# A retention stage whose modulation blocks arrive in halves, and block products whose loop is entered one step later

## The chip, the cores and the metric

The kernel runs on one core of a Trainium2 chip. The metric is the device time of one execution in microseconds. Before the change the median of 3 runs is 2062.81 us (2061.7 to 2069.7). The engines are TensorE (PE), VectorE (DVE), ScalarE (ACT), GpSimd (POOL) and SyncE (SP), which issues every load.

## The reference

Two transformer-like blocks are computed on 512 rows of width 1024 in float32. The part that matters here is the first block:

```python
c_act = jax.nn.silu(c)
mod = jnp.einsum('bd,de->be', c_act, w_ada[l]) + b_ada[l]
shift1, scale1, gate1, shift2, scale2, gate2 = jnp.split(mod, N_MOD, axis=-1)
hmix = modulate(rmsnorm(x, g_norm1[l]), shift1, scale1)
proj = jnp.einsum('bsd,de->bse', hmix, w_in[l])
sb_q, sb_k, sb_v, r_q, r_k, r_v, r_g, br = jnp.split(proj, IN_SPLITS, axis=-1)
...
o_ret = retention(rq, rk, rv)               # 4 heads, q and k 256 wide, v 512
o_ret = jax.nn.silu(r_g) * head_rmsnorm(o_ret)
...
hffn = modulate(rmsnorm(x, g_norm2[l]), shift2, scale2)
a, u = jnp.split(jnp.einsum('bsd,df->bsf', hffn, w_ffn_in[l]), 2, axis=-1)
x = x + gate2[:, None, :] * jnp.einsum('bsf,fd->bsd', jax.nn.silu(a) * u, w_ffn_out[l])
```

`mod` is a product of one row with a 1024 by 6144 matrix. Its first two sixths (shift1, scale1) are computed at the kernel's start; the other four sixths (gate1, shift2, scale2, gate2) are computed during the four retention heads, one a head.

## The kernel before, in words

**Weights and precision.** Every float32 product is three products of split operands: high times high, high times low, low times high. Weights come in units of 128 x 1024 numbers (512 KB). SP loads a unit into one of four `raw` buffers, ScalarE writes its rounded high part `w_hi` (`split_hi`, line 649), GpSimd the rest `w_lo` (`split_lo`, line 577), and PE multiplies. SP may load unit u when GpSimd has split u-4 (semaphore `lo_ready`); ScalarE may split u when PE has used u-4 (`unit_used`). SP's instructions run strictly in the order in which they are written, so whatever SP waits for also holds back every load behind it. An `own` in the code signals a semaphore from an instruction and then waits for it, a `next` waits for one more count of it, a `skip` counts without a wait.

**A retention head** (loop over 4, SP from line 535, ScalarE from 795, VectorE from 1543, PE from 2641) uses 16 units, u0 to u0+15. PE makes q (units 0, 1) and k (2, 3), which VectorE rotates out of PSUM (`rotate`, lines 1522 to 1530), the values in token order (4 to 7), a gate tile (8), the scores (line 2653), a gate tile (9), the value products (line 2663), gate tiles (10, 11), the sum over the modulation, and the projection (12 to 15). The scores need the rotated q and k, and `rv`, the values that ScalarE copies from PSUM after `split_hi` of unit 10. The value products need `rsc`, the scores times the decay table, which VectorE makes (line 1557).

**Modulation in a head.** The head's part of `w_ada` comes in eight blocks of 128 x 1024 through one buffer, `ada1`. For each, VectorE multiplies the block by one number of `c_act` for each partition and adds it to `adac` (`ada_steps`, line 1399; line 1398 for the first block, which only multiplies). VectorE does two steps after rotating q, six after rotating k, and then `rsc`. SP issues block 0 ahead of the load of unit 3, and blocks 1 to 7 ahead of units 6 to 12. Block m waits until `ada_used` shows that the m blocks of this head before it were used: `ada_used` is 16 when the heads begin (the first two sixths of `mod` count 2 for each of its 8 parts), and 8 are added in a head. PE waits for all eight before it sums `adac` over the partitions.

**Block products.** The 22 tiles of the FFN's input product are made in pairs (gate and value part). Two are computed plainly, the other 20 with a scheme of seven half-size products that saves one of eight (`product`, lines 2757 to 2759). A block takes two units. For each, VectorE and ScalarE make four sums of weight blocks (`first_sums`, `last_sums`, lines 1676 to 1686) and split them (`sum_low`, line 1690; ScalarE `two_sums_hi`, `last_sum_hi`), and combine PE's partial results: ScalarE copies the first (`first_product`) into `tn[:, 0]`; VectorE adds (`middle`, lines 1746 to 1749), which frees two half banks that PE waits for (`bank_free`); VectorE completes the gate part (`whole`), ScalarE applies silu (`fast_gate`), VectorE multiplies (`hidden`, line 1698). The work on block n and the sums for the weights of block n+2 alternate in one loop body for two blocks. Ahead of the loop stand the operands' own splits, the sums for the first two blocks, and `hidden(1)` of the second plain tile, whose gate part ScalarE leaves in `gate_t[:, 0]`, which is the same memory as `tn[:, 0]`.

Of the kernel before, what the change touches and what calls it, by code (L numbers as in the profile page):

```python
# [36 lines left out]
ALU = mybir.AluOpType  # L37
# [6 lines left out]
T = 512  # L44
# [111 lines left out]
FAST = 2  # L156
DOWN_AT = (("acc", 0), ("acc", 1), ("aux", 3), ("aux", 4), ("aux", 2), ("aux", 0), ("aux", 1), ("aux", 5))
# [54 lines left out]
def build_program(nc, dram):  # L212
    ctx = ExitStack()
    with ctx:
# [211 lines left out]
        def sem(name):  # L426
# [9 lines left out]
            "ada0_loaded0", "ada0_loaded1", "ada0_loaded2", "ada0_loaded3", "ada1_loaded", "ada_used",  # L436
# [45 lines left out]
        def _(sp_):  # L482
# [52 lines left out]
            with sp_.Fori(0, RET_H) as i:  # L535
                for j in range(16):
                    if j == 3 or 6 <= j < 13:

                        n = At(2 * KT + max(j - 5, 0), i, 8)
                        sp_.wait_ge(S["ada_used"], n.val())  # L540
                        sp_.dma_start(ada1[:], dram["ada"][bass.ds((n + -2 * KT).val(), 1), :, :]
                                      .rearrange("a p n -> (a p) n")).then_inc(S["ada1_loaded"], 16)
                    load(At(U0["ret"] + j, i, 16))
                    if j == 3:

                        sp_.wait_ge(S["decay_free"], i + 1)
                        sp_.dma_start(decay[:], dram["tables"][:, bass.ds(i * T + 2 * T, T)]
                                      ).then_inc(S["decay_loaded"], 16)
# [95 lines left out]
        def _(act):  # L644
# [276 lines left out]
            def gate_tile(src):  # L921
                own["gate_ready"].own(f(gate_t[:, 0, :], src, ACT.Silu))

            act.wait_ge(unit_used, ff0 + 1)
            gate_tile(bank(At(0)))
# [16 lines left out]
            gate_tile(aux[:, 0:T])  # L942
            split_hi(At(ff0 + 6))
            own["sum_split"].next(5)
            copy_block(At(ff0 + 7))
            split_diff(At(ff0 + 7))
            two_sums_hi(1, None)
            last_sum_hi(1)

# [9 lines left out]

            with loop(act, (FT - FAST) // 2 - 1, [(own["sum_made"], 2), (own["logits_ready"], 2), (own["gate_ready"], 2),  # L960
                                                  (own["tile_done"], 8), (own["oraw_ready"], 4), (own["sum_hi"], 2),
                                                  (own["sum_split"], 2), (own["pair_made"], 2), (own["pair_hi"], 2)]) as i:
                for n in range(2):
                    u = At(ff0 + 2 * FAST + 4 + 2 * n, i, 4)
                    first_product(n)
                    own["sum_split"].next()
                    copy_block(u + 1)
                    split_hi(u)
                    fast_gate(n)
                    split_diff(u + 1)  # L970
                    two_sums_hi(n, At(done + 4 * n + 4, i, 8))
                    last_sum_hi(n)

# [10 lines left out]
            first_product(0)  # L984
# [362 lines left out]
        def _(dve):  # L1347
# [46 lines left out]
            def ada(w, dst, k):  # L1394

                c = c_act[:, k:k + 1]
                if k == 0:
                    return V.tensor_scalar(dst[:], w, c, None, ALU.mult)
                return V.scalar_tensor_tensor(dst[:], w, c, dst[:], ALU.mult, ALU.add)  # L1399
# [112 lines left out]
            def ada_steps(n):  # L1512
                for _ in range(n):
                    k = own["ada1_loaded"].at.c // 16 % KT
                    own["ada1_loaded"].next(16)
                    own["ada_used"].own(ada(ada1[:], adac, k))
# [26 lines left out]
            with loop(dve, RET_H, [(own["recip_ready"], 1), (own["rs_ready"], 1), (step, 10 + 3 + 6 + 1 + 1 + 16), (own["qk_rot"], 2), (own["ada_used"], 8), (own["ada1_loaded"], 16 * KT),  # L1543
# [135 lines left out]
            def last_sums(u, again=True):  # L1679

                a, b = raw[u.slot(RING)], raw[(u + 1).slot(RING)]
                s2 = sums12[:, T:2 * T]
                own["sum_made"].own(V.tensor_tensor(b[:, 0:T], b[:, T:2 * T], s2, ALU.subtract))
                if again:
                    own["pair_split"].next()
                own["pair_made"].own(V.tensor_tensor(sum4, a[:, T:2 * T], s2, ALU.subtract))
# [40 lines left out]
            operand_low(t_lo[:, 2, :, :], x21, t_hi[:, 2, :, :], 4)  # L1727
            own["sum_hi"].skip(2)
            sum_low(0)
            operand_low(x_lo[:, 0:HALF_K, h1], x12, x_hi[:, 0:HALF_K, h1], 5)  # L1730
            own["sum_hi"].skip(2)
            dve.wait_ge(unit_used, ff0 + 4)
            hidden(1, aux[:, 5 * T:6 * T], gate_t[:, 0, :])
            first_sums(At(ff0 + 6))
            last_sums(At(ff0 + 6))
            sum_low(1)

# [21 lines left out]

            with loop(dve, (FT - FAST) // 2 - 1, [(step, 6), (own["oraw_ready"], 4), (own["sum_made"], 2), (own["pair_split"], 2),  # L1760
# [3 lines left out]
                for n in range(2):  # L1764
                    u = At(ff0 + 2 * FAST + 4 + 2 * n, i, 4)
                    middle(n, i * 2 + (FAST + n))
# [4 lines left out]
                    sum_low(n)  # L1771

# [4 lines left out]
            middle(0, FT - 2)  # L1777
# [565 lines left out]
        def _(pe):  # L2343
# [297 lines left out]
            with loop(pe, RET_H, [(own["qk_rot"], 2), (own["rv_ready"], 4), (own["rsc_ready"], 1), (own["sq_ready"], 1), (own["recip_ready"], 1),  # L2641
                                  (own["ada_used"], 8), (own["tile_split"], 4)]) as i:
# [26 lines left out]
                own["ada_used"].next(KT)  # L2669
# [825 lines left out]
```

## Time and profile before

| what | value |
|---|---|
| median of 3 runs | 2062.81 us |
| profiled execution | 2065.78 us |
| its span, first to last instruction | 2064.0 us |
| mean granted TensorE clock | 0.994 of 2.4 GHz |
| PE busy | 2018.4 us, 98% |
| VectorE, ScalarE, GpSimd busy | 1044.8, 943.5, 921.0 us |
| weight units loaded | 322 of 512 KB, 3.5 us to landing |
| modulation blocks in retention | 32 of 512 KB, 3.6 us to landing |
| VectorE's idle time before steps 1 to 7 of the heads, for their blocks | 91.0 us |

Engines' busy times overlap and don't add up to the span. "Idle before, and what ended it" says which event an engine was waiting for; idle time of an engine that nobody waits for costs nothing. The profile's first page shows each engine in 40 slices of the span, so one slice is 51.6 us.

### The profile page before, as it was taken

The numbers are of one execution on the slowest core, as the hardware profiler recorded it, in microseconds if no ns is written. First come the engines' busy times: TensorE is split into PE (matmuls) and PEld (weight loads), VectorE is DVE, ScalarE is ACT, GpSimd is POOL, SyncE is SP. The second block draws the span as 40 slices with busy tenths as digits, with TensorE's granted clock in tenths as the row PEclk, the third lists the DMA queues.
The fourth block names the chain that finished last, engine by engine and source line by source line (L and its number), as shares of the span: only waits on it lengthen the run. The fifth ranks groups of instructions, "written<-read, shape, count | busy, mean of one in ns | idle before, by whom it ended". The sixth has DMA issues, their size and how long they took to land.

```text
span 2064.0 us, 31064 instructions
## 1 busy us (share of the span) xinstructions
PE 2018.4 (98%) x11334; PEld 1676.8 (81%) x11334; DVE 1044.8 (51%) x1370; ACT 943.5 (46%) x1191; POOL 921.0 (45%) x430
## 2 busy tenths in 40 slices
PE   9999999999999999999999999988999999999999
PEld 5888878787878788889998887777898778888887
DVE  4354434354545454766664437876671267555312
ACT  4476652323323243545554247668653335444321
POOL 3232233343434344355554436768355134444453
PEclk9999999999999999999999999999999999999999
DMA  8111123424242422223333222210244123233331
GB/s 333 61 63 61 62 77 102 143 91 158 86 163 86 163 87 97 70 95 111 102 102 102 92 92 70 74 62 3 87 139 133 31 82 102 92 98 95 102 102 62
DMA packets 56105, 202.87 MB, mean 98 GB/s; under 512 B 6224, under 2 KB 8400, under 8 KB 54608
## 3 DMA queue, kind: packets, MB, share of 16 engines
q1 hardware_dynamic: 56016, 201.65, 29.4%
q8 instruction: 60, 0.98, 0.2%
q14 instruction: 29, 0.24, 0.0%
HBM read 199.53 MB, written 2.10 MB: 98 GB/s over the span
## 4 chain that ended last, share of the span: by engine, by line
PE 77%; issue 8%; DVE 6%; ACT 4%; POOL 4%; DMA 0%; POOLq 0%; DVEq 0%; ACTq 0%; SPq 0%
PE acc L2359 13%; PE acc L2361 13%; PE acc L2360 13%; PE aux L2359 6%; PE aux L2361 6%; PE aux L2360 6%; PE aux L2757 3%; PE aux L2759 3%; PE aux L2758 3%; POOL w_lo L577 3%; PE acc L2663 2%; PE aux L2561 1%; DVE qkvf L2017 1%; POOL cfy L615 1%; PE aux L2653 1%
## 5 line engine op out<-in xcount | busy, mean ns | idle before, releaser
L577 POOL TENSOR_TENSOR w_lo<-raw,w_hi 128x1024 fp32r<-128x1024 f32 x315 | 772.6, 2457 | 1086.3 <-ACT w_hi L649 1085.4
L649 ACT ACTIVATE w_hi<-raw 128x1024 fp32r<-128x1024 f32 x315 | 333.0, 1061 | 609.3 <-PE acc L2361 287.7
L2359 PE MATMUL acc<-x_hi,w_hi 128*128 128x512 f32 (+1 forms) x1016 | 399.5, 393 | 8.2 <-DVEq L1357 4.0
L2360 PE MATMUL acc<-x_lo,w_hi 128*128 128x512 f32 (+1 forms) x1016 | 392.8, 387 | 0.0
L2361 PE MATMUL acc<-x_hi,w_lo 128*128 128x512 f32 (+1 forms) x1016 | 392.8, 387 | 0.0
L2359 PEld LDWEIGHTS acc<-x_hi,w_hi 128*128 128x128 f32 x1016 | 191.1, 188 | 52.5 <-DVEq L1357 6.0
L2361 PEld LDWEIGHTS acc<-x_hi,w_lo 128*128 128x128 f32 x1016 | 191.2, 188 | 39.5
L2360 PEld LDWEIGHTS acc<-x_lo,w_hi 128*128 128x128 f32 x1016 | 191.4, 188 | 37.2 <-issue 0.5
L1399 DVE SCALAR_TENSOR_TENSOR adac<-ada,c_act,adac 128x1024 f32<-128x1024 f32 x28 | 38.3, 1366 | 91.5 <-DMA ada<-in_ada 91.0
L615 POOL TENSOR_TENSOR cfy<-cfy,tn 128x512 f32<-128x512 f32 x51 | 69.6, 1364 | 22.3 <-ACT tn L649 19.6
L2359 PE MATMUL aux<-x_hi,w_hi 128*128 128x512 f32 x192 | 75.0, 391 | 1.3 <-POOL w_lo L577 1.3
L2360 PE MATMUL aux<-x_lo,w_hi 128*128 128x512 f32 x192 | 74.7, 389 | 0.0
L2361 PE MATMUL aux<-x_hi,w_lo 128*128 128x512 f32 x192 | 74.7, 389 | 0.0
L2359 PE MATMUL aux<-w_hi,x_hi 128*128 128x512 f32 x160 | 63.8, 399 | 0.7 <-DVE x_lo L1429 0.7
L2361 PE MATMUL aux<-w_hi,x_lo 128*128 128x512 f32 x160 | 62.4, 390 | 0.0
L2360 PE MATMUL aux<-w_lo,x_hi 128*128 128x512 f32 x160 | 62.4, 390 | 0.0
L2359 PE MATMUL acc<-g_hi,w_hi 128*128 128x512 f32 (+1 forms) x154 | 58.1, 378 | 0.0
L2361 PE MATMUL acc<-g_hi,w_lo 128*128 128x512 f32 (+1 forms) x154 | 57.9, 376 | 0.0
L2360 PE MATMUL acc<-g_lo,w_hi 128*128 128x512 f32 (+1 forms) x154 | 57.4, 373 | 0.0
L2360 PE MATMUL aux<-h_low,w_hi 128*128 128x512 f32 x132 | 52.5, 397 | 0.0
L2359 PE MATMUL acc<-orh,w_hi 128*128 128x512 f32 x128 | 51.0, 398 | 0.9 <-DVEq L1357 0.9
L2360 PE MATMUL acc<-orl,w_hi 128*128 128x512 f32 x128 | 50.3, 393 | 0.0
(627 smaller groups left out, 4568.3 us busy)
## 6 DMA issues: line engine op xcount, KB each, us to landing
raw<-in_weights SPq DMA_DIRECT2D x322, 512.0 KB, 3.5
ada<-in_ada SPq DMA_DIRECT2D x32, 512.0 KB, 3.6
ada<-in_ada_first SPq DMA_DIRECT2D x8, 1024.0 KB, 12.3
resid<-in_x SPq DMA_DIRECT2D x2, 1024.0 KB, 6.1
out<-resid SPq DMA_DIRECT2D x16, 128.0 KB, 1.8
decay<-in_tables SPq DMA_DIRECT2D x4, 256.0 KB, 3.5
memf<-in_mem SPq DMA_DIRECT2D x1, 1024.0 KB, 5.1
angles<-in_tables SPq DMA_DIRECT2D x1, 512.0 KB, 5.0
```

The lines of the kernel that those rows point to most:

```text
L577: nc.gpsimd.tensor_tensor(lo_home(u), raw[s][:], hi_home(u).bitcast(F32), ALU.subtract).then_inc(lo_ready, 1)
L615: tap_used.own(nc.gpsimd.tensor_tensor(cfy[:, n, :], cfy[:, n, :], product(tap_used.at.c), ALU.add))
L649: return nc.scalar.activation(out, in_, func, **kw)
L1399: return V.scalar_tensor_tensor(dst[:], w, c, dst[:], ALU.mult, ALU.add)
L2017: ins = V.scalar_tensor_tensor(y[:, d:], bank(t)[:, 0:T - d], w, y[:, d:], ALU.mult, ALU.add)
L2359: M(out, a_hi, b_hi, start=first, stop=False)
L2360: M(out, a_hi, b_lo, start=False, stop=False)
L2361: return M(out, a_lo, b_hi, start=False, stop=last)
L2663: m = M(bank(t)[:, j * P:T], rv[:, j, e * P:(e + 1) * P], rsc[:, a:a + w], start=j == 0, stop=j == NB - 1)
L2757: M(out, wh[:, a], hi[:, k, :], start=first and k == 0, stop=False, skip_group_check=True)
L2758: M(out, wh[:, a], lo[:, k, :], start=False, stop=False, skip_group_check=True)
L2759: m = M(out, wl[:, a], hi[:, k, :], start=False, stop=k == HALF_K - 1, skip_group_check=True)
```

## The change

Two independent parts.

1. In a retention head each modulation block is loaded as two transfers of 128 x 512 (256 KB), columns 0 to 511 and 512 to 1023, each with a semaphore of its own (`ada1_loaded`, `ada2_loaded`). The blocks 0 to 7 go out ahead of units 6 to 13. VectorE does each step as two instructions of 512 columns; each counts one `ada_used`, so a head counts 16. SP waits ahead of half h of block m for 16 (the state at the start) + 16 for each head done + 2m + h.
2. In the block products the loops of VectorE and ScalarE are turned: `middle` and `first_product` move from the front of the body to its end, for the next block. The first `middle(0)` stands ahead of the loop, between the third and the fourth sum for units ff0+6 and ff0+7; `hidden(1)` and `sum_low(1)` follow. `gate_tile(1)` writes `gate_t[:, 1]`. The order of `sum_low(0)` and the split of `x_lo` is swapped.

```diff
--- before.py
+++ after.py
+UNIT_HALF = (slice(0, 512), slice(512, 1024))
@@ SP, retention @@
             with sp_.Fori(0, RET_H) as i:
                 for j in range(16):
-                    if j == 3 or 6 <= j < 13:
-
-                        n = At(2 * KT + max(j - 5, 0), i, 8)
-                        sp_.wait_ge(S["ada_used"], n.val())
-                        sp_.dma_start(ada1[:], dram["ada"][bass.ds((n + -2 * KT).val(), 1), :, :]
-                                      .rearrange("a p n -> (a p) n")).then_inc(S["ada1_loaded"], 16)
+                    if 6 <= j < 14:
+                        for h, c in enumerate(UNIT_HALF):
+
+                            n = At(j - 6, i, 8)
+                            sp_.wait_ge(S["ada_used"], At(2 * KT + 2 * (j - 6) + h, i, 16).val())
+                            sp_.dma_start(ada1[:, c], dram["ada"][bass.ds(n.val(), 1), :, c]
+                                          .rearrange("a p n -> (a p) n")).then_inc(S[("ada1_loaded", "ada2_loaded")[h]], 16)
                     load(At(U0["ret"] + j, i, 16))
...
@@ ScalarE, block products @@
-            gate_tile(bank(At(0)))
+            gate_tile(0, bank(At(0)))
...
-            gate_tile(aux[:, 0:T])
+            gate_tile(1, aux[:, 0:T])
             split_hi(At(ff0 + 6))
...
+            own["sum_split"].next(5)
+            copy_block(At(ff0 + 7))
+            first_product(0)
+            split_diff(At(ff0 + 7))
+            two_sums_hi(1, None)
+            last_sum_hi(1)
...
                 for n in range(2):
                     u = At(ff0 + 2 * FAST + 4 + 2 * n, i, 4)
-                    first_product(n)
                     own["sum_split"].next()
...
                     last_sum_hi(n)
+                    first_product(1 - n)
@@ VectorE, retention @@
             def ada_steps(n):
                 for _ in range(n):
                     k = own["ada1_loaded"].at.c // 16 % KT
-                    own["ada1_loaded"].next(16)
-                    own["ada_used"].own(ada(ada1[:], adac, k))
+                    for h, c in zip(("ada1_loaded", "ada2_loaded"), UNIT_HALF):
+                        own[h].next(16)
+                        own["ada_used"].own(ada(ada1[:, c], adac[:, c], k))
@@ VectorE, block products @@
+            operand_low(x_lo[:, 0:HALF_K, h1], x12, x_hi[:, 0:HALF_K, h1], 5)
             own["sum_hi"].skip(2)
             sum_low(0)
-            operand_low(x_lo[:, 0:HALF_K, h1], x12, x_hi[:, 0:HALF_K, h1], 5)
             own["sum_hi"].skip(2)
-            dve.wait_ge(unit_used, ff0 + 4)
-            hidden(1, aux[:, 5 * T:6 * T], gate_t[:, 0, :])
-            first_sums(At(ff0 + 6))
-            last_sums(At(ff0 + 6))
-            sum_low(1)
...
+            first_sums(At(ff0 + 6))
+            third_sum(At(ff0 + 6))
+            middle(0, FAST)
+            fourth_sum(At(ff0 + 6))
+            dve.wait_ge(unit_used, ff0 + 4)
+            hidden(1, aux[:, 5 * T:6 * T], gate_t[:, 1, :])
+            sum_low(1)
...
                 for n in range(2):
                     u = At(ff0 + 2 * FAST + 4 + 2 * n, i, 4)
-                    middle(n, i * 2 + (FAST + n))
                     first_sums(u)
                     whole(n)
                     last_sums(u)
                     hidden(i * 2 + (FAST + n), at_tile(hf, i * 2 + (FAST + n)), fast_banks(n)[0])
                     sum_low(n)
+                    middle(1 - n, i * 2 + (FAST + n + 1))
...
@@ PE, retention @@
-                own["ada_used"].next(KT)
+                own["ada_used"].next(2 * KT)
```

## Rows read from the trace of the kernel before

**Rows 1.** The profile's first page: busy time, and the granted clock in 40 slices.
```profile
PE 2018.4 (98%) x11334; PEld 1676.8 (81%) x11334; DVE 1044.8 (51%) x1370; ACT 943.5 (46%) x1191; POOL 921.0 (45%) x430
PEclk9999999999999999999999999999999999999999
```

**Rows 2.** PE's waits over the span: total, times, longest, in us.
```profile
PE aux L2653 <- ACT rv L649: 3.5, 1, 3.5
```

**Rows 3.** Timeline, VectorE, second head: start, duration, line, op, [idle before].
```profile
456.58 0.75 DVE L1398 TENSOR_SCALAR adac<-ada,c_act 128x1024 f32<-128x1024 f32 x1
461.06 1.28 DVE L1399 SCALAR_TENSOR_TENSOR adac<-ada,c_act,adac 128x1024 f32<-128x1024 f32 x1 [3.73 <-DMA ada<-in_ada]
...
464.83 1.63 DVE L1527 TENSOR_TENSOR rk<-rk,sqt 128x512 f32<-128x512 f32 x1
...
467.33 0.69 DVE L1530 TENSOR_TENSOR rk<-rk,sqt 128x512 f32<-128x512 f32 x1
...
494.98 2.06 DVE L1557 TENSOR_TENSOR rsc<-aux,decay 128x512 f32<-128x512 f32 x4 [0.21 <-DVE adac L1399]
```

**Rows 4.** Timeline, SP's issues in the second head.
```profile
457.51 0.33 SPq L541 DMA_DIRECT2D ada<-in_ada  x1
458.03 0.33 SPq L492 DMA_DIRECT2D raw<-in_weights  x1
...
480.14 0.33 SPq L492 DMA_DIRECT2D raw<-in_weights  x1
```

**Rows 5.** Timeline, ScalarE and GpSimd, second head.
```profile
462.37 1.06 ACT L649 ACTIVATE w_hi<-raw 128x1024 fp32r<-128x1024 f32 x1 [9.09 <-DMA raw<-in_weights]
485.70 2.47 ACT L649 ACTIVATE rv<-aux 128x512 f32<-128x512 f32 x4
...
463.51 2.40 POOL L577 TENSOR_TENSOR w_lo<-raw,w_hi 128x1024 fp32r<-128x1024 f32 x1 [7.62 <-ACT w_hi L649]
```

**Rows 6.** Timeline, PE, first and second head; last a window (span, busy times, clock, DMA).
```profile
383.99 6.21 PE L2653 MATMUL aux<-rq,rk 128*128 128x512 f32 x16 [3.49 <-ACT rv L649]
...
395.53 1.67 PE L2663 MATMUL acc<-rsc,rv 128*128 128x512 f32 x4
...
490.11 4.48 PE L2653 MATMUL aux<-rq,rk 128*128 128x512 f32 x16
...
499.91 2.32 PE L2663 MATMUL acc<-rsc,rv 128*128 128x512 f32 x8
...
383.90:390.20 6.30, 6.21 (x17) 3.64 (x18) 2.25 (x2) 2.98 (x4) 2.43 (x2) 0.73 0.70 228
```

**Rows 7.** Loads to landing, at 336 and 424 us; timeline of VectorE, first head.
```profile
decay<-in_tables SPq DMA_DIRECT2D x1, 256.0 KB, 3.2
...
raw<-in_weights SPq DMA_DIRECT2D x1, 512.0 KB, 3.4
...
346.82 2.67 DVE L1398 TENSOR_SCALAR adac<-ada,c_act 128x1024 f32<-128x1024 f32 x1
```

**Rows 8.** Timeline of the block products: PE, ScalarE, VectorE.
```profile
881.28 0.38 PE L2757 MATMUL aux<-t_hi,wc_hi 128*128 128x256 f32 x1 [2.21 <-DVE x_lo L1694]
888.31 0.39 PE L2757 MATMUL aux<-x_hi,w_hi 128*128 128x256 f32 x1 [2.41 <-DVE tn L1746]
...
881.26 0.60 ACT L649 ACTIVATE acc<-raw 128x512 f32<-128x512 f32 x1 [3.57 <-DVE x_lo L1694]
...
883.46 0.69 DVE L1683 TENSOR_TENSOR raw<-raw,acc 128x512 f32<-128x512 f32 x1
...
887.84 0.42 DVE L1746 TENSOR_TENSOR tn<-tn,aux 128x256 f32<-128x256 f32 x1 [0.31 <-DVE wc_lo L1690]
...
898.78 0.42 DVE L1746 TENSOR_TENSOR tn<-tn,aux 128x256 f32<-128x256 f32 x1 [1.25 <-PE aux L2759]
...
908.72 0.42 DVE L1746 TENSOR_TENSOR tn<-tn,aux 128x256 f32<-128x256 f32 x1 [1.26 <-PE aux L2759]
```

More of the change, by code:

```diff
@@ L435, in build_program @@
             "decay_free", "decay_loaded", "consts_loaded", "x_loaded", "tables_loaded", "consts_ready", "stored",
-            "ada0_loaded0", "ada0_loaded1", "ada0_loaded2", "ada0_loaded3", "ada1_loaded", "ada_used",
+            "ada0_loaded0", "ada0_loaded1", "ada0_loaded2", "ada0_loaded3", "ada1_loaded", "ada2_loaded", "ada_used",
             "ada_rows_done",
@@ L919, in shifted_hi, with gate_tile @@
                     (step if k < HALF_K - 1 else own["sum_hi"]).own(ins)
-            def gate_tile(src):
-                own["gate_ready"].own(f(gate_t[:, 0, :], src, ACT.Silu))
+            def gate_tile(n, src):
+                own["gate_ready"].own(f(gate_t[:, n, :], src, ACT.Silu))
             act.wait_ge(unit_used, ff0 + 1)
-            gate_tile(bank(At(0)))
+            gate_tile(0, bank(At(0)))
             nc.scalar.sem_inc(acc_free[0], 1)
@@ L941, in _ @@
             own["tile_f"].next()
-            gate_tile(aux[:, 0:T])
+            gate_tile(1, aux[:, 0:T])
             split_hi(At(ff0 + 6))
[L944 to L948, printed above, removed]
             def first_product(n):
@@ L982, in down_hi @@
                 own["tile_hi"].own(f(h_high(k), hf[:, k, :]))
-            first_product(0)
             split_hi(At(U0["ff_out"]))
@@ L1397, in ada @@
                 if k == 0:
-                    return V.tensor_scalar(dst[:], w, c, None, ALU.mult)
-                return V.scalar_tensor_tensor(dst[:], w, c, dst[:], ALU.mult, ALU.add)
+                    return V.tensor_scalar(dst, w, c, None, ALU.mult)
+                return V.scalar_tensor_tensor(dst, w, c, dst, ALU.mult, ALU.add)
             def invert():
@@ L1542, in _ @@
             own["tile_done"].skip(PAIRS)
-            with loop(dve, RET_H, [(own["recip_ready"], 1), (own["rs_ready"], 1), (step, 10 + 3 + 6 + 1 + 1 + 16), (own["qk_rot"], 2), (own["ada_used"], 8), (own["ada1_loaded"], 16 * KT),
+            with loop(dve, RET_H, [(own["recip_ready"], 1), (own["rs_ready"], 1), (step, 10 + 3 + 6 + 1 + 1 + 16), (own["qk_rot"], 2), (own["ada_used"], 16), (own["ada1_loaded"], 16 * KT),
+                                   (own["ada2_loaded"], 16 * KT),
                                    (own["rsc_done"], 1), (own["rsc_ready"], 1), (own["decay_free"], 1),
@@ L1679, in last_sums, with third_sum, fourth_sum @@
             def last_sums(u, again=True):
-                a, b = raw[u.slot(RING)], raw[(u + 1).slot(RING)]
-                s2 = sums12[:, T:2 * T]
-                own["sum_made"].own(V.tensor_tensor(b[:, 0:T], b[:, T:2 * T], s2, ALU.subtract))
+                third_sum(u)
+                fourth_sum(u, again)
+            def third_sum(u):
+                b = raw[(u + 1).slot(RING)]
+                own["sum_made"].own(V.tensor_tensor(b[:, 0:T], b[:, T:2 * T], sums12[:, T:2 * T], ALU.subtract))
+            def fourth_sum(u, again=True):
+                a, s2 = raw[u.slot(RING)], sums12[:, T:2 * T]
                 if again:
@@ L1775, in down_low @@
                 own["tile_split"].own(V.tensor_tensor(h_low[:, k, :], hf[:, k, :], h_high(k).bitcast(F32), ALU.subtract))
-            middle(0, FT - 2)
             whole(0)
@@ L2641, in _ @@
             with loop(pe, RET_H, [(own["qk_rot"], 2), (own["rv_ready"], 4), (own["rsc_ready"], 1), (own["sq_ready"], 1), (own["recip_ready"], 1),
-                                  (own["ada_used"], 8), (own["tile_split"], 4)]) as i:
+                                  (own["ada_used"], 16), (own["tile_split"], 4)]) as i:
                 u0, t0 = At(U0["ret"], i, 16), At(t_ret, i, 20)
```

## The prediction

> **What bounds the kernel now.** I read the profile's first page first. TensorE (PE) is busy for 98% of the span and its granted clock is full in every slice [rows 1], so the kernel is bound by TensorE nearly everywhere, and an edit can gain only where TensorE waits. The second view is the list of PE's waits: in the four retention heads (313 to 732 us) there is one wait worth the name, 3.5 us in the first head, for the values `rv` that ScalarE copies [rows 2]. The third is the timeline of the block products, where PE waits twice before their loop, 2.21 and 2.41 us, and never inside it [rows 8]. So the two parts of the change have at most about 3.5 and 4.6 us of waits to remove, plus what the clock costs after them. What they can lose isn't bounded in this way: a wait new to every head counts four times. The fourth view is therefore the timeline of one undisturbed head, the second, engine by engine [rows 3 to 6].
>
> **Modulation blocks, before.** SP's queue carries weights and modulation blocks in one order. Block m goes out when m blocks of the head are used, so the transfers are serial with VectorE's steps, and each weight unit stands behind its block. One turn is 3.55 us from issue to VectorE's start (457.51 to 461.06), 1.28 us of VectorE and 0.18 us until SP issues again (a step ends at 457.33, the issue is at 457.51): 5.0 us [rows 3, 4]. Block 0 was loaded far ahead. The chain ends just in time: VectorE's `rsc`, which follows the eighth step, ends at 497.04 (494.98 + 2.06), and PE wants it for the value products at 499.91 [rows 3, 6]. 2.9 us are spare. `rv` ends at 488.17 and PE wants it at 490.11 [rows 5, 6], 1.9 us spare.
>
> **Modulation blocks, after.** The deciding line is the new wait. Half number q of a head (q = 2m + h) waits for 16 + q uses, and VectorE now counts one use per half. So half 1 of a block isn't issued beside half 0: it waits until VectorE has used half 0, and half 0 of the next block until both are used. The separate semaphores and separate halves of the buffer would allow two transfers in flight; the counts don't. Sixteen serial turns stand where seven stood. Block 0 also moves from ahead of load 3 to ahead of load 6; its half 0 has its count already and is there in time, its half 1 is not.
>
> A half moves 256 KB. VectorE's part halves to about 0.66 us (1.28 for 1024 columns, 0.69 for 512 [rows 3]); the first block's 0.75 becomes 0.4. The transfer doesn't halve. The one 256 KB load that goes out ahead of weights lands in 3.2 us [rows 7], so for half 1, which has a weight unit 0.52 us behind it, I take 3.2. For half 0 with nothing behind it I take 2.85: a unit alone lands in 3.4 [rows 7], less about 0.6 for half the bytes. The ends are 1.8 us (half the 3.55) and 3.55. A turn of two halves is then 3.2 + 2.85 + 2 x (0.66 + 0.18) = 7.7 us against 5.0.
>
> The Trainium skill, DMA: Bandwidth & Descriptors, section on the anatomy of one DMA, gives a fixed part of about 2.0 us and 436 GB/s on top, fitted on another issuing path. It would make an estimate of 2.6 us for a half and 3.2 for a block; the trace has 3.55 for a block, so the fixed part is larger here. By it two halves would come to 6.9 us: also longer than one block.
>
> **A second hindrance, GpSimd.** VectorE's ops on SBUF operands that start while GpSimd's `w_lo` split runs end only after it: the `rk` op at 464.83 takes 1.63 instead of 0.69 and ends 0.55 us after GpSimd's split (463.51 + 2.40 = 465.91) [rows 3, 5]. Before, the split ran in the gap between two modulation steps. After, count from the issue of half 1: weight unit at 0.52; ScalarE's split 3.9 us on (4.34 behind a full block, 458.03 to 462.37 [rows 4, 5], about 3.5 if alone); GpSimd runs from 1.14 to 3.54 after ScalarE's start, so from 5.56 to 7.96. The next half 0 is landed at 3.2 + 0.66 + 0.18 + 2.85 = 6.9, in the midst of it. It ends at 7.96 + 0.55 = 8.51, and the turn becomes 8.69 us. The landing may be off by 1 us either way before this changes.
>
> The Trainium skill, SBUF — State Buffer, section Who interferes with whom, says that a VectorE op with two SBUF inputs and a GpSimd op that reads SBUF exclude each other for a whole instruction, the first to issue winning. The modulation steps 1 to 7 are of this kind, and by the rule as by the row they are held; the turn would be 8.69 us by both.
>
> **The sum for a head.** Block 0's half 0 is used by 456.98 (456.58 + 0.4). Half 1 is issued at 457.15 and used at 460.75; one turn of 8.69 later, its next half held by GpSimd as above, block 1's half 1 goes out at 465.85 and is used at 469.7. The rotation of `rk` follows. It took 5.7 us (462.34 to 468.02 [rows 3]); with its GpSimd wait now longer (the split ends about 473.8) it ends at 475.9. Block 2's half 0 is long there, its half 1 goes out at 476.83. Five turns of 8.69 bring block 7's half 1 to 520.3, used at 524.2. `rsc` takes 2.06: PE starts the value products at 526.5 instead of 499.91, 26.6 us late. Part of this is met earlier: the weight unit ahead of `rv` goes out at 494.7 (480.14 before [rows 4]), `rv` ends about 502.2, and the scores start 12 us late; the rest, 12.6 us, PE waits for `rsc`. After such a wait the scores run slower: in the first head they took 6.21 us after 3.49 us idle, 4.48 without, and the granted clock averaged 0.73 over them, so part of them ran at the lower of its two levels, 1.2 GHz [rows 6]. Behind the first wait this is hidden in the second; on the value products I add the same 1.8 us. A head: 28.4 us. The load queue runs free after the last half, as the ring was full again by then before, so nothing is regained and nothing carried over: heads 2 to 4 cost 85.2 us. In head 1 block 0's step waited for GpSimd (346.82 + 2.67 = 349.49 [rows 7]); a half would end about 349.3, the same chain gives 418.8 against 395.53 [rows 6], 23.3 + 1.8 = 25.1 us, its old wait included. Retention: +110.3 us.
>
> **Block products.** Inside the loop the cyclic order of both engines stays as it is, so the period of 9.94 us (898.78 to 908.72), with VectorE waiting for PE in each, stays. What changes is the way in. The first wait (2.21 us, for `x_lo`) stays: the two ops that PE awaits there only swap places. For the second, PE waited until VectorE's first `middle` (887.84), which came behind `hidden(1)`, all four sums and `sum_low(1)`. It now comes behind the third sum. ScalarE's copy ends at 881.86 with or without `hidden(1)` before it, so the sums keep their times, the third ends at 884.15 [rows 8], and PE needs `middle` at 885.90: the 2.41 us go, with about 1.8 us of slow clock (72 products from 888.31 to 898.78 less 0.2; at 84 in 9.94 they need 8.5). What is late next: fourth sum, `hidden(1)` and `sum_low(1)` now stand between `middle(0)` and the loop, and end about 890.0. The loop's chain (two sums, whole, two sums, hidden, ScalarE's split, sum_low) takes 7.0 us, so `middle(1)` frees its bank at 897.4; PE, which gained, wants it at 895.8. A new wait of about 1.7 us, with 0 to 1.9 us of slow clock behind it; then VectorE has caught up. Net gain 0.6 to 2.5 us; I take 1.5. `gate_tile(1)` writes the other half of `tn` at no cost.
>
> **Total.** The profiled execution took 2065.8 us (2064.0 span and 1.8 around it), 3.0 above the median. 2065.8 + 110.3 - 1.5 = 2175; off the median of 2062.8 it is 2172, which I predict.
>
> **Rivals.**
> (a) The halves are serial, but escape GpSimd: turns of 7.7 us, the rotation at 5.7. The chain ends at 474.5 + 14 x 3.03 = 516.9, the value products start at 519.2, a head costs 21.1 and the first 17.8, total 2062.8 + 81.1 - 1.5 = 2142; with halves of 2.5 us 30 us less (14 x 0.53 x 4), 2112. For it: GpSimd's split starts only 1.3 us before the half lands. Against: that is well inside the 2.4 us.
> (b) The other side: half transfers that go out together and give the weights way sooner. It would take PE waiting for no half at all: 3.5 us and 1.7 of slow scores in the first head go, and the full 4.2 of the block products, 2053. It decides from a turn below 5.0 us, so if a half landed within 1.7 us. Against: SP's counts, and 3.2 in the row.
> (c) The weights' ring and the spare time hide it, within 0.5% (2053 to 2073). Against: 2.9 us are spare, and seven turns outgrow that when one is 0.4 us longer.
> (d) PE's clock stays low for longer after waits of 12 us than after 3.5: another 1.7 to 3 us at eight places, 2186 to 2196.
>
> **Numbers.** The forecast 0.62, (a) 0.22, (b) 0.04, (c) 0.03, (d) 0.09. 0.5% is about what a measurement of this kernel can tell from no change. Faster 0.04, same 0.03, slower 0.93. The range takes the forecast, (a) down to halves of about 2.7 us and the near end of (d): 2122 to 2190.
>
> **What would show it.** In the profile after: SP's second half issued about 0.2 us behind VectorE's step on the first half (if both go out 0.4 us apart, (b)); 16 modulation steps a head in pairs; half 0's steps at 1.5 to 2 us each for the GpSimd wait (0.66 for (a)); two PE waits in each head, at the scores for `rv` and at the value products for VectorE's `rsc`, each about 12 us (7 and 8 for (a)); heads of 133 us instead of 104. In the block products: one wait for `x_lo` as before, the next, if any, one block later and shorter. I am wrong if PE has no wait for `rsc`, or if retention keeps its length.

## The result, and the profile after

The changed kernel takes 2178.82 us, the median of 4 runs (2171.18 to 2180.99); the kernel before took 2062.26 in the same session (2060.84 to 2069.7). The ratio is 1.055, 95% interval 1.0533 to 1.0567: slower by 116.6 us. The prediction was 2172 us, range 2122 to 2190. The profiled execution took 2178.27 us, its span 2176.5.

The profile's first page of the changed kernel, and the list of PE's waits over its span:

```profile
PE 2036.6 (94%) x11334; PEld 1681.4 (77%) x11334; DVE 1083.6 (50%) x1402; ACT 943.6 (43%) x1191; POOL 918.7 (42%) x430
PEclk9999999798897989999999999999999999999999
```
```profile
PE acc L2673 <- DVE rsc L1560: 48.0, 4, 12.8
PE aux L2663 <- ACT rv L651: 47.6, 4, 12.2
...
PE acc L2369 <- POOL w_lo L579: 3.3, 4, 1.2
```

The number of products is the same as in [rows 1]. PE's busy time is 18.2 us longer, and the clock row, full before, has five slices below 9, all within the heads. The two waits of four heads are 95.6 us; before there was the one of 3.5 [rows 2]. Third view, the windows by stage (span, busy times by engine, granted clock, DMA share, GB/s): the second head, then the stretch of the block products that answers to 886 to 930 us before; last that stretch before.

```profile
441.00:574.30 133.30, 107.63 (x459) 84.11 (x459) 59.31 (x65) 30.74 (x37) 38.97 (x16) 0.90 0.28 94
...
1001.30:1045.30 44.00, 42.41 (x359) 42.21 (x358) 30.99 (x46) 24.68 (x34) 28.23 (x15) 1.00 0.37 120
```
```profile
886.00:930.00 44.00, 41.69 (x339) 41.69 (x340) 28.61 (x43) 22.75 (x32) 27.27 (x14) 0.96 0.36 115
```

The second head takes 133.3 us. From one head's value products to the next are 135.5, 134.8 and 134.3 us, where before they lay 104.4 apart. Now the timelines of the second head that answer to [rows 3 to 6]. SP's issues first ("x2" is a pair; the second number is the time from the first issue of the pair to the end of the second):

```profile
502.42 0.33 SPq L493 DMA_DIRECT2D raw<-in_weights  x1
505.42 6.17 SPq L543 DMA_DIRECT2D ada<-in_ada  x2
511.79 0.33 SPq L493 DMA_DIRECT2D raw<-in_weights  x1
515.35 4.86 SPq L543 DMA_DIRECT2D ada<-in_ada  x2
520.40 0.33 SPq L493 DMA_DIRECT2D raw<-in_weights  x1
```

VectorE, ScalarE and GpSimd about the turn at 502 us, and PE's two waits:

```profile
504.50 0.75 DVE L1400 SCALAR_TENSOR_TENSOR adac<-ada,c_act,adac 128x512 f32<-128x512 f32 x1 [2.78 <-DMA ada<-in_ada]
508.44 2.65 DVE L1400 SCALAR_TENSOR_TENSOR adac<-ada,c_act,adac 128x512 f32<-128x512 f32 x1 [3.19 <-DMA ada<-in_ada]
514.42 0.75 DVE L1400 SCALAR_TENSOR_TENSOR adac<-ada,c_act,adac 128x512 f32<-128x512 f32 x1 [3.33 <-DMA ada<-in_ada]
...
550.64 2.07 DVE L1560 TENSOR_TENSOR rsc<-aux,decay 128x512 f32<-128x512 f32 x4 [0.19 <-DVE adac L1400]
...
507.04 1.06 ACT L651 ACTIVATE w_hi<-raw 128x1024 fp32r<-128x1024 f32 x1 [10.89 <-DMA raw<-in_weights]
515.68 1.06 ACT L651 ACTIVATE w_hi<-raw 128x1024 fp32r<-128x1024 f32 x1 [7.58 <-DMA raw<-in_weights]
524.46 1.06 ACT L651 ACTIVATE w_hi<-raw 128x1024 fp32r<-128x1024 f32 x1 [7.72 <-DMA raw<-in_weights]
525.42 2.47 ACT L651 ACTIVATE rv<-aux 128x512 f32<-128x512 f32 x4
...
508.18 2.38 POOL L579 TENSOR_TENSOR w_lo<-raw,w_hi 128x1024 fp32r<-128x1024 f32 x1 [9.56 <-ACT w_hi L651]
...
527.94 6.67 PE L2663 MATMUL aux<-rq,rk 128*128 128x512 f32 x16 [11.60 <-ACT rv L651]
...
552.84 10.48 PE L2673 MATMUL acc<-rsc,rv 128*128 128x512 f32 x32 [12.75 <-DVE rsc L1560]
```

The value products of the first head after, and of the second head before:

```profile
417.36 11.65 PE L2673 MATMUL acc<-rsc,rv 128*128 128x512 f32 x32 [11.05 <-DVE rsc L1560]
```
```profile
499.91 8.79 PE L2663 MATMUL acc<-rsc,rv 128*128 128x512 f32 x32
```

The reader sees the serial chain. A block's half 1 lands (step at 504.50), VectorE uses it for 0.75 us, SP issues half 0 of the next block 0.17 us later (505.42), and the step on that one starts 3.02 us behind the issue, at 508.44. There GpSimd has been in its split since 508.18: the step ends at 511.09, 0.53 us after the split's end at 510.56. SP issues half 1 of this block only then (its weight unit, 0.53 us behind it, is seen at 511.79), and its step starts at 514.42. Two waits of about 12 us stand in the head where none stood, and the value products take 10.48 us in place of 8.79.

In the block products, PE and VectorE, for [rows 8]:

```profile
995.19 0.38 PE L2767 MATMUL aux<-t_hi,wc_hi 128*128 128x256 f32 x1 [0.89 <-DVE wc_lo L1699]
...
998.56 0.39 PE L2767 MATMUL aux<-x_hi,w_hi 128*128 128x256 f32 x1 [0.29 <-DVE tn L1750]
...
PE aux L2767 <- DVE tn L1750: 1.9, 2, 1.6
...
992.65 1.23 DVE L1703 TENSOR_TENSOR x_lo<-hf,x_hi 128x1024 fp32r<-128x1024 f32 x1
993.91 1.23 DVE L1699 TENSOR_TENSOR wc_lo<-acc,wc_hi 128x1024 fp32r<-128x1024 f32 x1
...
993.06 3.05 POOL L579 TENSOR_TENSOR w_lo<-raw,w_hi 128x1024 fp32r<-128x1024 f32 x1 [1.52 <-ACT w_hi L651]
```

The first wait fell from 2.21 us to 0.89, the second from 2.41 to 0.29, and one of 1.6 is new a block later. The lines of the kernel before that answer to the last three, `sum_low(0)` first:

```profile
877.37 1.22 DVE L1690 TENSOR_TENSOR wc_lo<-acc,wc_hi 128x1024 fp32r<-128x1024 f32 x1
878.62 2.60 DVE L1694 TENSOR_TENSOR x_lo<-hf,x_hi 128x1024 fp32r<-128x1024 f32 x1
...
877.77 2.38 POOL L577 TENSOR_TENSOR w_lo<-raw,w_hi 128x1024 fp32r<-128x1024 f32 x1 [1.52 <-ACT w_hi L649]
```

Before, GpSimd started 0.40 us behind `sum_low(0)`, and neither was stretched (1.22 and 2.38 us); it was 0.85 us ahead of `x_lo`, and that took 2.60 us. After, `x_lo` starts 0.41 us ahead of GpSimd, takes 1.23, and GpSimd takes 3.05 instead. From a tile that both traces show at the head of the stage (868.53 before, 983.79 after) to VectorE's third `middle` were 40.2 us, now 35.5: 4.7 us gained.

Retention is therefore +115.3 us in these two traces (983.79 less 868.53), block products are -4.7, and 1.9 us more lie behind them, in small waits and clock; the sum is the 112.5 us between the profiled executions.

### The profile page after: what moved, and what is told of

Read it like the earlier page. It is cut to its first block, busy times and chain, and to the rows that moved or that the text cites. A ratio compares the mean times of both kernels' runs of the same rounds, so it can differ in the third digit from the quotient of the medians.

```text
span 2176.5 us, 31301 instructions
## 1 busy us (share of the span) xinstructions
PE 2036.6 (94%) x11334; PEld 1681.4 (77%) x11334; DVE 1083.6 (50%) x1402; ACT 943.6 (43%) x1191; POOL 918.7 (42%) x430
## 4 chain that ended last, share of the span: by engine, by line
PE 65%; DVE 11%; issue 8%; DMA 8%; POOL 4%; ACT 4%; SPq 0%; DVEq 0%; POOLq 0%; ACTq 0%
PE acc L2369 11%; PE acc L2371 11%; PE acc L2370 11%; DMA ada<-in_ada 7%; PE aux L2369 4%; PE aux L2371 4%; PE aux L2370 4%; DVE adac L1400 3%; PE aux L2767 3%; PE aux L2769 3%; PE aux L2768 3%; POOL w_lo L579 3%; PE acc L2673 2%; PE aux L2571 1%; DVE qkvf L2027 1%
## 5 line engine op out<-in xcount | busy, mean ns | idle before, releaser
L2369 PE MATMUL acc<-x_hi,w_hi 128*128 128x512 f32 (+1 forms) x1016 | 399.8, 394 | 12.2 <-DVEq L1358 4.7
L1400 DVE SCALAR_TENSOR_TENSOR adac<-ada,c_act,adac 128x512 f32<-128x512 f32 x56 | 74.5, 1331 | 159.3 <-DMA ada<-in_ada 158.2
L2673 PE MATMUL acc<-rsc,rv 128*128 128x512 f32 (+3 forms) x128 | 44.2, 512 | 48.0 <-DVE rsc L1560 48.0
L2673 PEld LDWEIGHTS acc<-rsc,rv 128*128 128x128 f32 x128 | 26.4, 226 | 66.7 <-issue 62.3
L2663 PE MATMUL aux<-rq,rk 128*128 128x512 f32 (+3 forms) x64 | 28.2, 609 | 47.6 <-ACT rv L651 47.6
L2663 PEld LDWEIGHTS aux<-rq,rk 128*128 128x128 f32 x64 | 14.5, 255 | 61.3 <-ACT rv L651 49.3
```

The source lines that it names most:

```text
L1400: return V.scalar_tensor_tensor(dst, w, c, dst, ALU.mult, ALU.add)
L2369: M(out, a_hi, b_hi, start=first, stop=False)
L2663: m = M(aux[:, a:a + w], rk[:, k, j * P:(j + 1) * P], rq[:, k, j * P:T], start=k == 0 and j != 3, stop=k == RET_QT - 1, skip_group_check=True)
L2673: m = M(bank(t)[:, j * P:T], rv[:, j, e * P:(e + 1) * P], rsc[:, a:a + w], start=j == 0, stop=j == NB - 1)
```

## The experiments

**Which part does it.** The block products' part alone, and retention's part alone. The first takes the retention edits back; its core:

```diff
-                    if 6 <= j < 14:
-                        for h, c in enumerate(UNIT_HALF):
+                    if j == 3 or 6 <= j < 13:
...
-                    for h, c in zip(("ada1_loaded", "ada2_loaded"), UNIT_HALF):
-                        own[h].next(16)
-                        own["ada_used"].own(ada(ada1[:, c], adac[:, c], k))
+                    own["ada1_loaded"].next(16)
+                    own["ada_used"].own(ada(ada1[:], adac, k))
```

> The block products' part alone (their loops turned, x_lo ahead of sum_low(0), gate_tile in the other half of tn), retention as in the kernel before. In the changed kernel the third middle of the block products starts 35.5 us after the tile at 983.79, before it was 40.2 us after the one at 868.53. Theory: the 4.7 us between them are this part's own and add to the rest, 2062.3 - 4.7 = 2057.6 us. Rival: they come from the different state in which retention leaves the queues and the clock, and this run shows the 1.5 us of the forecast or nothing, 2060.8 to 2062.3.

Measured: 2057.29 us, ratio to before 0.9965 (0.9953 to 0.9977). Faster by 7 us, more than the prediction's 1.5 and more than the 4.7 of the trace. The block products themselves give 4.7 again: from the tile at their head (864.93) to the third `middle` are 35.4 us. But that tile stands 3.6 us earlier than in the kernel before (868.53), although the code ahead of it is the same. PE's waits in this trace:

```profile
PE aux L2764 <- DVE tn L1747: 1.9, 2, 1.6
...
PE aux L2660 <- ACT rv L650: 0.9, 2, 0.5
```

The `rv` wait of the first head, 3.5 us in [rows 2], is 0.5 here. One modulation step of that head differs by 1.9 us, the kernel before first:

```profile
361.43 3.21 DVE L1399 SCALAR_TENSOR_TENSOR adac<-ada,c_act,adac 128x1024 f32<-128x1024 f32 x1
```
```profile
360.92 1.28 DVE L1399 SCALAR_TENSOR_TENSOR adac<-ada,c_act,adac 128x1024 f32<-128x1024 f32 x1
```

Four traces have retention as before. In two this step took 3.2 us and the wait is 3.5 and 4.2 us; in the other two it took 1.28 and the wait is 0.5 and 1.8. Which it is, is chance of the one execution, and the times scatter with it: the kernel before took 2061.05 to 2070.22 us over 22 executions, this run 2056.54 to 2059.97 over 6. The lowest of each are 4.5 us apart, so of the 7 us some 4.5 to 4.7 are the part's own. The second is the change with the block products as before:

> The modulation blocks in halves alone, block products as in the kernel before. Theory: the two parts add, so it loses what the changed kernel lost and 4.7 us more: 2178.8 + 4.7 = 2183.5 us, with two waits of PE of about 12 us in each head. Rival: some of the loss sits in the block products, and the run is under 2179 us.

Measured: 2183.86 us, ratio 1.0579 (1.0563 to 1.0595). Waits of 46.9 us for `rv` and 46.8 for `rsc` over four heads, as in the whole change. It is 5.0 us above the whole change, so the parts add.

**Are the counts the cause?** One use less is asked for, so that two halves are in flight; all else stays:

```diff
-                            sp_.wait_ge(S["ada_used"], At(2 * KT + 2 * (j - 6) + h, i, 16).val())
+                            sp_.wait_ge(S["ada_used"], At(2 * KT + 2 * (j - 6) + h - 1, i, 16).val())
```

> The changed kernel with one edit: half h of block m waits for one count less, so for the use of half h of block m-1 and no longer for the other half. Two transfers can be in flight. Theory (the counts make the halves serial, and that is the whole loss): a turn of a block falls from 9.0 us to about 3.2 + 0.75 + 0.18 = 4.1, at most 5.5 where GpSimd holds a step; both new waits of every head go, the first head's old wait too (3.5 and 1.8 us), and the block products' 4.7 us stay: about 2052 us. Rival (it is the halving itself, two landings of nearly full length and two steps that GpSimd can hold, so that the halves crowd each other): turns stay above 6 us and the time above 2100 us.

Measured: 2061.43 us, ratio 0.9985 (0.9976 to 0.9994). 117 us go with this one number. About 4 are left: run beside it, the block products' part with whole blocks took 2057.29. The time is 9 us above what was expected: two halves in flight are no better than one whole block. SP's issues in its second head:

```profile
474.41 3.13 SPq L543 DMA_DIRECT2D ada<-in_ada  x2
477.73 0.33 SPq L493 DMA_DIRECT2D raw<-in_weights  x1
479.63 3.15 SPq L543 DMA_DIRECT2D ada<-in_ada  x2
482.97 0.33 SPq L493 DMA_DIRECT2D raw<-in_weights  x1
483.80 3.19 SPq L543 DMA_DIRECT2D ada<-in_ada  x2
```

The next pair goes out at 488.49. A turn is 4.2 to 5.2 us, 4.7 on average, against 5.0 before; some steps are still held by GpSimd (2.52 us), and in the first head PE waits 3.7 us for `rsc`.

**Does the new place of block 0 cost?** The kernel before, with its whole blocks moved to ahead of loads 6 to 13:

```diff
-                    if j == 3 or 6 <= j < 13:
+                    if 6 <= j < 14:
...
-                        n = At(2 * KT + max(j - 5, 0), i, 8)
+                        n = At(2 * KT + j - 6, i, 8)
```

> The kernel before with one edit: whole blocks, but block 0 goes out ahead of unit 6 and blocks 1 to 7 ahead of units 7 to 13, as the change places them. Theory: the place costs nothing, since block 0 has its count and lands long before its step; the chain of blocks keeps its 5.0 us turns and its end, and each unit from 6 on goes out one turn earlier, so ScalarE's rv of the first head comes in time: 3.5 us of wait and 1.8 of slow scores go, 2057.2 us. Rival: the move has a share in the loss (block 0 late for its step, the chain later by a turn of 5 us at each head): 2062.3 + 4 x 2.1 = 2071 us.

Measured: 2062.32 us, ratio 0.9989 (0.9978 to 1.0001). The move costs nothing. The gain of 5 us that the theory expected didn't come either: the `rv` wait is gone, but PE waits 1.7 us for `rsc` in the first head.

**Why did the block products gain more?** The kernel before with only `x_lo` moved ahead of `sum_low(0)`, then the block products' part without this swap:

```diff
+            operand_low(x_lo[:, 0:HALF_K, h1], x12, x_hi[:, 0:HALF_K, h1], 5)
             own["sum_hi"].skip(2)
             sum_low(0)
-            operand_low(x_lo[:, 0:HALF_K, h1], x12, x_hi[:, 0:HALF_K, h1], 5)
             own["sum_hi"].skip(2)
```

> The kernel before with one edit in the block products: the split of x_lo stands ahead of sum_low(0) instead of behind it. Theory: x_lo, with two SBUF inputs, starts before GpSimd's split instead of under it, and sum_low(0), which reads PSUM, runs beside that split; PE's first wait falls from 2.2 to 0.9 us and the slow clock behind it (1.8 us) may go too: 1.3 to 3.1 us less than before. The second wait of 2.4 us stays. Rival (all of the 4.7 us come from middle standing earlier): 0 us.

> Block products turned as in the change, but with x_lo behind sum_low(0) as before; retention as before. Theory: the first wait stays at 2.2 us with its slow clock, the second (2.4 us) goes, one of at most 1.7 us comes a block later: 1.5 to 3.4 us less than before. Rival (the swap counts for nothing): the same as the block products' part whole, whose ratio to before was 0.9965.

Measured: the swap alone 2063.27 us, ratio 0.9993 (0.998 to 1.0006); without the swap 2058.99, ratio 0.998 (0.9968 to 0.9991). The lines of PE in the swap alone:

```profile
882.40 0.39 PE L2757 MATMUL aux<-t_hi,wc_hi 128*128 128x256 f32 x1 [0.84 <-DVE wc_lo L1690]
...
889.43 0.58 PE L2757 MATMUL aux<-x_hi,w_hi 128*128 128x256 f32 x1 [3.95 <-DVE tn L1746]
```

The swap takes 1.37 us off the first wait and the second, which hangs on VectorE's own chain, grows by 1.54: no gain. Without the swap the waits are 2.20, 0.29 and 1.58, and 4.1 us are gained in the timing, over the 1.5 to 3.4 that were expected. The traces say it with less scatter. From the tile at the stage's head to the third `middle` are 40.2 us before, 39.9 with the swap alone, 36.9 with the loops turned alone and 35.4 with both. So the turned loops gain 3.3 us, and the swap gains 0.3 by itself and 1.4 once the second wait is gone.

**How much of the loss is GpSimd's hold?** GpSimd's split of retention's weight units is cut to 64 columns, so that it is short (the low parts of the other columns are left out):

```diff
-            split_units(U0["sb_qk"], U0["ff_in"] + 2 * FAST)
+            split_units(U0["sb_qk"], U0["ret"])
+            with pool.Fori(0, RET_H * 4) as i:
+                for j in range(RING):
...
+                    nc.gpsimd.tensor_tensor(lo_home(u)[:, 0:64], raw[s][:, 0:64], hi_home(u).bitcast(F32)[:, 0:64],
+                                            ALU.subtract).then_inc(lo_ready, 1)
+            split_units(U0["merge"], U0["ff_in"] + 2 * FAST)
```

> The changed kernel, with GpSimd's split of the retention heads' weight units cut to 64 of 1024 columns, so that GpSimd is busy for about 0.2 us instead of 2.4 for each (the low parts of the other columns are left out). Theory: GpSimd's hold on VectorE is a third of the loss. The 56 modulation steps of the heads took 1.33 us in the mean instead of 0.75, 32 us in all, and the rk op 1.4 us more in each head, 6 us: 2178.8 - 38 = 2141 us, turns of about 7.6 us instead of 9.0. Rival (the landings alone set the turns): 2176 to 2179 us.

Measured: 2132.76 us, ratio 1.0329 (1.0309 to 1.0348), 8 us under the theory; 46 us of the 117 go. The modulation steps of both kernels (duration min/median/max in ns, first and last start), the change first:

```profile
L1400 DVE SCALAR_TENSOR_TENSOR adac<-ada,c_act,adac x56: 750/753/2721, 354.9 to 818.8; 128x512 f32<-128x512 f32 x56
```
```profile
L1408 DVE SCALAR_TENSOR_TENSOR adac<-ada,c_act,adac x56: 750/751/754, 353.2 to 773.4; 128x512 f32<-128x512 f32 x56
```

No step is held any more. Five turns in the second head took 7.38 us each in place of 8.85, so the hold is 1.5 us of a turn. The waits are still 32.4 us for `rsc` and 24.3 for `rv`: 16 serial halves alone. The short split also makes each low part ready some 2 us sooner for PE and SP. Whether a part of the 46 us comes from that was not tried.

**How much is the landing?** Each half brings 128 of its 512 columns (64 KB in place of 256); the rest is left out, and the buffer is set to zero once:

```diff
+                            c = slice(512 * h, 512 * h + 128)
                             sp_.dma_start(ada1[:, c], dram["ada"][bass.ds(n.val(), 1), :, c]
```

> The changed kernel with each half transfer cut from 512 to 128 columns, 64 KB instead of 256 (the rest of the modulation matrix is left out; a memset of 0.9 us ahead of the heads is added). Issues, counts and VectorE's steps are unchanged. Theory: the landing hardly shrinks with size (3.55 us for 512 KB, 2.7 for 256 KB, so about 2.2 for 64 KB), and half 0's step mostly waits for GpSimd anyhow; with 0.5 us less on the 7 or 8 landings of a head that nothing else covers: 15 us less, 2164 us, both waits of PE still there in every head. Rival (the bytes are what counts): 14 landings of a head shorter by 1.2 us or more, 67 us less, 2112 us.

Measured: 2093.21 us, ratio 1.0138 (1.0118 to 1.0157). Both theories missed, by 71 us and by 19. The loads (KB, median us to landing) and the steps:

```profile
ada<-in_ada SPq DMA_DIRECT2D x64, 64.0 KB, 1.9
```
```profile
L1401 DVE SCALAR_TENSOR_TENSOR adac<-ada,c_act,adac x56: 750/751/948, 355.5 to 737.9; 128x512 f32<-128x512 f32 x56
```

One of half 0's steps, and GpSimd's split beside it:

```profile
488.77 0.75 DVE L1401 SCALAR_TENSOR_TENSOR adac<-ada,c_act,adac 128x512 f32<-128x512 f32 x1 [2.03 <-DMA ada<-in_ada]
...
489.25 2.52 POOL L580 TENSOR_TENSOR w_lo<-raw,w_hi 128x1024 fp32r<-128x1024 f32 x1 [3.31 <-ACT w_hi L652]
```

A landing is 0.8 us shorter than the 2.7 of the change. Two landings stand between the issue that the weight unit follows and half 0's step, so this step comes 1.6 us earlier against GpSimd's split. It now starts 0.48 us ahead of it (488.77 and 489.25) and isn't held. 0.8 x 14 landings x 4 heads is 45 us, and the hold's 46 go too: 91, where 86 were measured. So the landing has a cliff: a little less of it takes away the hold as well.

**What do two steps cost by themselves?** Whole blocks at their old places; VectorE uses each in two steps. The block products are as in the change.

```diff
-                    for h, c in zip(("ada1_loaded", "ada2_loaded"), UNIT_HALF):
-                        own[h].next(16)
+                    own["ada1_loaded"].next(16)
+                    for c in UNIT_HALF:
                         own["ada_used"].own(ada(ada1[:, c], adac[:, c], k))
```

> The changed kernel with the transfers as they were before (whole blocks of 512 KB, block 0 ahead of unit 3, blocks 1 to 7 ahead of units 6 to 12, each waiting for the block before it), but VectorE still takes each in two steps of 512 columns. Theory (the serial halves make the loss, VectorE's two steps hardly any): a turn is 3.55 + 2 x 0.75 + 0.13 + 0.18 = 5.4 us instead of 5.0, 7 turns are 2.6 us longer, which the 2.9 us spare ahead of rsc just cover, a few us at most; with the block products' gain 2057 to 2063 us. Rival (GpSimd holds the second step of each block, since it comes later than the one step did, and the turns go past 6 us): 7 us and more a head, 2085 us or more.

Measured: 2066.73 us, ratio 1.0015 (1.0005 to 1.0025), 4 us over the top of what was expected. Two steps and the turn they make:

```profile
479.76 1.54 DVE L1399 SCALAR_TENSOR_TENSOR adac<-ada,c_act,adac 128x512 f32<-128x512 f32 x2 [3.95 <-DMA ada<-in_ada]
485.02 1.54 DVE L1399 SCALAR_TENSOR_TENSOR adac<-ada,c_act,adac 128x512 f32<-128x512 f32 x2 [3.72 <-DMA ada<-in_ada]
...
PE aux L2661 <- ACT rv L650: 10.4, 4, 6.3
```

A turn is 5.26 us in place of 5.0, as two steps take 1.54 and one takes 1.28. The 2.9 us spare for `rsc` covered it; the expectation had forgotten the other chain, `rv` with 1.9 spare, through the weight units queued behind the blocks. By the ratios, two steps on whole blocks cost about 10 us (1.0015 less 0.9965), and the serial halves the other 110 (1.055 less 1.0015).

**Is there a better order?** The block products' part with each weight unit ahead of its whole block, and with the blocks moved to loads 6 to 13:

```diff
+                    load(At(U0["ret"] + j, i, 16))
                     if j == 3 or 6 <= j < 13:
...
-                    load(At(U0["ret"] + j, i, 16))
```

> The block products' part of the change with whole modulation blocks as before, and in SP's order each weight unit ahead of the block that stood ahead of it. Theory: the weights come a turn of 5.0 us sooner, rv is never waited for, and the chain of blocks keeps its turns: the first head's wait (0.45 to 4 us by chance of GpSimd's holds) goes, 2055 to 2058 us and less scatter than before. Rival: a block now waits behind a load that waits for its raw buffer, the chain ends later than the 2.9 us spare, and PE waits for rsc: 2062 us or more.

> The block products' part of the change, with whole modulation blocks placed as the change places its halves: block 0 ahead of unit 6, blocks 1 to 7 ahead of units 7 to 13. Theory: the two gains add where they are in different places, 2062.3 of the move alone less the block products' 5 to 7 us: 2055 to 2057 us. Rival: they are not additive, since the move trades the wait for rv for one of 1.7 us for rsc in the first head: as the block products' part alone, 2057 to 2059 us.

Measured: 2058.32 us, ratio 0.9971 (0.9958 to 0.9984), and 2058.46, ratio 0.997 (0.9956 to 0.9985). The waits moved (0.8 us and 3.4 us for `rsc`, none for `rv`), the time didn't: the move added nothing to the block products' gain. Both tie with the block products' part alone (ratio 0.9965), and all three are a little faster than the kernel before.

## Why the prediction came out, step by step

- **The counts make the halves serial: right.** SP issued each half 0.17 us behind VectorE's step, and one use less in the count gave 117 us back.
- **GpSimd holds half 0's step: right.** It ended 0.53 us behind the split, as forecast with 0.55, and without the long splits 46 us went. The margin was luck in part: the forecast had GpSimd start 1.3 us ahead of half 0's landing, and in the traces it started 0.2 to 1.15 us ahead of the 23 steps that it held. The quarter loads showed how near that is, as 0.8 us off each landing was enough for no hold, which is what rival (a) says. The Trainium skill, SBUF — State Buffer, section Who interferes with whom, says that whichever issues first holds the shared port pair for its whole instruction. The traces agree in both directions, here and in the block products (2.60 and 1.23 us for `x_lo`, 2.38 and 3.05 for GpSimd).
- **The turn: 8.69 us forecast, 8.85 measured** (502.42 to 546.66 in five turns). The mis-sized term is ScalarE's split behind its weight unit's issue: 3.9 us in the forecast, 4.62, 3.89 and 4.06 in the lines above and 4.1 in the mean of the five turns. VectorE's step was mis-sized too, 0.75 us where 0.66 was taken from the 1.28 and 0.69 of [rows 3], so half of the columns took well over half of the time; but in a held turn the end of GpSimd's split sets the time, and the step isn't in the sum.
- **Landings: 3.2 and 2.85 forecast**, from issue to the step's start. The turn shown has 3.16 and 3.02; the second head's blocks 2 to 7 have 2.56 to 3.56 us for half 1, 2.9 in the mean, and 2.49 to 3.02 for half 0, 2.8 in the mean. So both were taken a little long, half 1 by 0.3 us. In a held turn that hardly counts, as the wait for GpSimd takes it up; unheld, a turn was 7.38 us (short splits), where 7.7 was forecast. The Trainium skill, DMA: Bandwidth & Descriptors, section on the anatomy of one DMA, whose fit is for another issuing path, would give an estimate of 2.15 us for 64 KB and 2.6 for 256 KB. The loads' own rows have 1.9 and 2.7, so mostly a fixed part here too, but not a larger one, as the prediction inferred from the block: the part that grows with the bytes is the larger.
- **Two waits of 12 and 12.6 us: right.** 11.6 to 12.2 for `rv`, 11.0 to 12.8 for `rsc`.
- **Slow products after a wait: near.** The value products took 11.65, 10.48, 11.32 and 10.74 us in the four heads against 8.79, so 1.7 to 2.9 us more, 2.3 in the mean, where 1.8 was taken; the second head's mean clock was 0.90. Rival (d), a clock low for longer, asked for 1.7 to 3 us on top at each place and fell: the value products have 0.5 on top in the mean.
- **Rivals (b) and (c) fell with the counts**: (b) needed turns below 5.0 us, (c) turns at most 0.4 us longer than that.
- **A head's cost, 28.4 us forecast, 29.9 to 31.1 measured** by the spacing of the value products; the first head's products were 21.8 late, forecast 23.3. From the end of block 0's first step to the value products the second head took 71.1 us, by the forecast 69.5: 0.8 of the 1.6 are in the five turns, 0.4 in the last landing (3.56 us), the rest in small gaps. The slow value products add 0.5 a head. PE also waited 0.3 to 1.2 us for GpSimd's `w_lo` of a late unit in each head, 3.3 in all, which the forecast had not; but this wait lies ahead of the one for `rv`, and what PE loses there it waits less later. Retention came to +115.3 in the traces, against 110.3.
- **Block products: -1.5 forecast, -4.7 in the trace and -5.0 in the timing. This step failed**, at the sentence that the first wait stays as the two ops "only swap places". They don't have the same inputs: `x_lo` reads two tiles in SBUF and contends with GpSimd's split, `sum_low(0)` reads one from PSUM (`acc`), took 1.23 us and ran beside it (1.22 before, beside the split too). With `x_lo` first it started ahead of GpSimd's split. The first wait fell to 0.89, where 2.2 was expected to stay. The clock behind it, 0.96 over 886 to 930 us in the trace before, was 1.00 over the stretch that answers to it, so the slow part that the forecast left standing went too. The stage's lengths in the single edits say how much of this is the swap: 1.4 us; the turned loops gave 3.3 where 1.5 was forecast. The removed wait (2.4 forecast, 2.1 measured) and the new one (1.7 and 1.6) were right.
- **The total**: 2172 against 2178.8. The 6.8 us are +5.0 of retention and -3.2 of block products in the traces, 1.9 behind them, and 3.0 by which the profiled execution of before lay above its median while that of after did not; these come to 6.7. The 3 us agree in size with the chance wait in the first head (0.5 and 1.8 us, or 3.5 and 4.2, in different executions of the same code there): with the short ones the block products began at 864.9 us, with the long ones at 868.5 and 871.0.

What stays open: how much of the 46 us of the short splits is the hold alone, and the 1.9 us behind the block products. The same code there, from the fourth `middle` to the end, took 1144.8 to 1147.3 us over all thirteen traces, so 1.9 us is no more than this scatter.

## What to carry to other kernels

Splitting a transfer into halves with semaphores of their own does nothing unless the producer's wait count lets both be in flight: read the count, not the names. If it doesn't, the number of round trips doubles, each with most of the whole landing (2.7 us for half of what took 3.6), and a chain with 3 us to spare for seven turns is lost at once. Before counting on one queue's spare time, list every chain that hangs on it: here `rsc` had 2.9 us and `rv` 1.9.

## What the runs showed of the hardware

- An op of VectorE with two SBUF inputs and GpSimd's split hold each other up, and which started first, by 0.85 and by 0.41 us in two traces, decides which is stretched: 1.23 or 2.60 us on VectorE, 3.05 or 2.38 on GpSimd. An op with one input in PSUM, `sum_low(0)`, took 1.22 and 1.23 us beside the split in both. Moving an instruction by one place moved the wait to the other engine.
- A transfer's landing from SP's queue was 1.9 us for 64 KB, 2.7 for 256 KB and 3.6 for 512 KB: going to a quarter of the bytes took 0.8 us off the 2.7, not three quarters of it.
- A waiting chain can have a cliff. 0.8 us off each of 14 landings was worth 45 us over four heads by their number, and the hold went with it, worth 46 by the short splits, as the held step came in ahead of its rival: 86 us were measured.
